# Dense units of the mixer's steps made in quarters of two contraction tiles, some of them between the score waves and ahead of the products with the values

## The chip, the cores and the metric

One core of a Trainium2 chip runs the whole program. The time is that of one execution on the device, in microseconds (us). TensorE is PE in the profile, VectorE DVE, ScalarE ACT, GpSimd POOL, and SyncE SP; SP issues every transfer (DMA) that is spoken of here.

## What is computed

The reference is one inference step of a two-layer decoder over 1024 prompt tokens and 32 tokens of 8 running sequences (1056 rows of 1024 numbers, fp32). In each layer

```
m = W_out [ retention | HGRN2 | sliding-window attention with sinks ](x W_in)
x = LayerNorm(ALPHA * x + m)
x = LayerNorm(ALPHA * x + W_down relu(W_up x)^2)
```

The prompt goes through the three groups of heads in chunks of 128 tokens. A chunk needs the state of the chunk before it (retention, HGRN2) and the keys and values of that chunk (window attention).

## The kernel before, in words

Every product with a weight is made as three matmuls (`three`): the operands are split into a high part (written by ACT as a cast) and a low part (raw minus high, by POOL or DVE), and high x high, high x low and low x high are added up in PSUM.

The mixer of a layer (`mix`) is a software pipeline of steps, one more than there are tiles of tokens. In step s the front part of chunk s (its scores and its window weights), the heads of chunk s-1 and the gates of chunk s+1 are worked on at once. Each engine has its own hand-written program; they meet at semaphores alone, and each engine does its instructions in the order in which they stand.

On PE a step (`mix_step`) is: transposes of the front part (`front_transposes`), the level products of the heads (`heads_weights`, among them the small product with the constant `sel` that DVE needs for `diag`; it waits for ACT's `s_kT` in `front_copies`), the places "a1" and "a2", the scores of wave A (`front_scores`, heads 0, 1, 4, 5), `front_ret`, the heads' outputs (`heads_out`), the place "b", the scores of wave B (they wait until DVE has taken wave A out of the same PSUM banks), the place "c", the transposes of the window weights of wave A (`window_weights`; they wait for the weights that ACT has normed), the gates' transposes, those of wave B, the place "d", the products with the values (`window_out`; they wait for ACT's copy of the transposed weights, `probT`), and the transposes of the heads before.

At a **place** stands dense work that has nothing to do with the step's chunk. There are 28 dense units in a layer's mixer: 20 *late units* (`late_unit`: a block of 128 columns of the input projection for the tokens from 640 on, 8 contraction tiles x 3 matmuls of 416 columns, and in the middle 4 transposes of the unit before) and 8 *out units* (`out_unit`: a block of 128 columns of the output projection for the first 512 tokens, 8 x 3 matmuls of 512 columns). `PLACES` says how many units stand at which place, and `units_at` which ones. All engines read this table: ACT copies a unit out of PSUM, splits the weights of the next ones (`split_late`, `split_wo`); POOL makes their low parts; SP loads the weights (`load_late`, `load_wo`) and stores late units (`store_late`).

SP's program of a step (`step` in its `mix`) is: its dense work for "a1" and "a2", the load of the heads' inputs two chunks ahead (`next_h`, which waits for DVE's gate of this step), in step 5 a copy of two caches from HBM to HBM, the load of the values of the next chunk (`next_v`), and then its dense work for "b", "c", "d" and "e". In step 4 the order is written out apart. `load_wo(2)` belongs to out unit 0 and waits until that unit is done; ACT casts it (`split_wo`) when out unit 1 has its turn, and behind this cast stand, on ACT, `front_copies` of the next step.

Of the kernel before, what the change touches and what calls it, by code (L numbers as in the profile page):

```python
# [19 lines left out]
KT = DM // P  # L20
# [24 lines left out]
UNITS_B = LATE * GROUPS_B  # L45
# [131 lines left out]

PLACES = {(-1, "p"): 2, (-1, "q"): 1, (0, "a1"): 2, (0, "a2"): 1, (0, "c"): 1, (0, "e"): 1}  # L180
PLACES |= {(s, x): 1 for s in (1, 2, 3, 4) for x in ("a1", "a2", "c")}
PLACES |= {(s, x): 1 for s in (5, 6, 7) for x in ("a1", "c")}
PLACES |= {(8, "a1"): 1, (8, "d"): 1}
assert sum(PLACES.values()) == UNITS_B + KT

LOW_BEFORE = {1: (4,), 2: (6,), 4: (9,)}
LOW_THEN = {0: (3,), 1: (5,), 2: (7,), 3: (8,)}
# [8 lines left out]
OUT_AFTER = {4: (0,), 5: (2,), 6: (4,), 7: (6,)}  # L196


def units_at(step, place):

    if (step, place) not in PLACES:
        return range(0), range(0)
    keys = list(PLACES)
    a = sum(PLACES[k] for k in keys[:keys.index((step, place))])
    b = a + PLACES[step, place]
    return range(min(a, UNITS_B), min(b, UNITS_B)), range(max(a - UNITS_B, 0), max(b - UNITS_B, 0))

PRODUCTS = (("W11", "U11"), ("S2", "T2"), ("W12", "U21"), ("S3", "T3"), ("S1", "T1"), ("W22", "T4"), ("S4", "U22"))
# [45 lines left out]
def build(nc, A):  # L262
    ctx = ExitStack()
    with ctx:
# [605 lines left out]
        def _(sp):  # L870
# [255 lines left out]
            def mix(l):  # L1126
# [29 lines left out]
                def step(s):  # L1156
                    if s == 7:
                        last_rows()
                    dense(s, "a1")
                    dense(s, "a2")  # L1160
                    if s == 4:
                        dense(s, "c")
                        load_wo(l, 0)
                        load_wo(l, 1)
                        store_late(l, UNITS_B - 1)
                        rows_stored(UNITS_B - 1)
                        next_v(5)
                    if s != 3 and s + 2 < TILES:
                        next_h(s + 2)
                    if s == 5:  # L1170
                        for name, src in (("s_swa_k", "cache_swa_k"), ("s_swa_v", "cache_swa_v")):
                            sp.dma_start(A[name][bass.ds(l, 1), :, 0:WIN - NL, :],
                                         A[src][bass.ds(l, 1), :, NL:WIN, :]).then_inc(cache_out, 16)
                    if s and s != 4 and s + 1 < TILES:
                        next_v(s + 1)
                    if s != 4:
                        for place in "bcde":
                            dense(s, place)
                    if s == 3:
                        rows_stored(LATE_FRONT)  # L1180
                        next_h(5)
# [177 lines left out]
        def _(pe):  # L1359
# [84 lines left out]
                                 hi[:, k, :], lo[:, k, :], k == 0, k == KT - 1)  # L1444
                last.then_inc(proj_ready, 1)

            def late_unit(l, v):
                (G, b), n = late_block(v), UNITS_B * l + v
                cols, tok = slice(b * P, b * P + P), slice(LATE_AT, TOK)
                if b == 0:  # L1450
# [3 lines left out]
                if v >= 2:  # L1454
                    pe.wait_ge(late_free, n - 1)
                hi, lo = wl_hi[G % 2], wl_lo[G % 2]
                for k in range(KT):
                    if k == KT // 2 and v:
                        late_turn(l, v - 1)
                    last = three(ps[:, 6 + v % 2, 0:LATE_W], hi[:, k, cols], lo[:, k, cols],  # L1460
                                 u_hi[:, k, tok], u_lo[:, k, tok], k == 0, k == KT - 1)
                last.then_inc(late_ready, 1)

            def late_turn(l, v):

# [31 lines left out]
            def mix(l):  # L1497
# [279 lines left out]
                    last.then_inc(cpe.step("T"), 1)  # L1777

                def dense(step, place):
                    late, out = units_at(step, place)  # L1780
                    for v in late:
                        late_unit(l, v)
                    for unit in out:
                        out_unit(l, unit, unit, slice(0, 512))

                def mix_step(step):
                    g, f, h = chunk_at(l, step + 1), chunk_at(l, step), chunk_at(l, step - 1)
# [41 lines left out]
                for step in range(TILES + 1):  # L1829
                    mix_step(step)  # L1830

            def out_unit(l, s, unit, tok):
                n, q = 24 * l + unit, s % 2
                if unit == s or unit % 2 == 0:
                    pe.wait_ge(wo_hi_done, 16 * l + s + 1)
                    pe.wait_ge(wo_lo_done, 16 * l + s + 1)
                if unit == 0:
# [7 lines left out]
                for k in range(KT):  # L1845
                    last = three(ps[:, bank, 0:tok.stop - tok.start], wo_hi[q][:, k, :], wo_lo[q][:, k, :],
                                 u_hi[:, k, tok], u_lo[:, k, tok], k == 0, k == KT - 1)
                last.then_inc(out_ready, 1)

            def attend_out(l):  # L1850

# [215 lines left out]
        def _(act):  # L2067
# [123 lines left out]
            def mix(l):  # L2191
# [116 lines left out]
                def dense(step, place):  # L2308
                    late, out = units_at(step, place)
                    for v in late:  # L2310
                        if v:
                            rows_late(l, v - 1)
                        flatten_late(l, v)
                        if v in HIGH_AT and (place != "c" or step == 0):
                            split_late(l, HIGH_AT[v])
                    for unit in out:
                        split_wo(l, unit + 1)
                        collect_out(l, unit, unit, slice(0, 512))

                def mix_step(step):  # L2320
                    g, f, h = chunk_at(l, step + 1), chunk_at(l, step), chunk_at(l, step - 1)
                    if f:
                        front_copies(f)
                        gates_out(f)
                    dense(step, "a1")
                    dense(step, "a2")
                    if f and not f.prompt:
                        decode_keys(f)
                    if f:
                        front_sum(f)  # L2330
                        front_levels(f)
                    if h:
                        heads_square(h)
                    if f and f.prompt:
                        window_exps(f, "A")
                    elif f:
                        decode_exps(f)
                    if h:
                        heads_root(h)
                    dense(step, "b")  # L2340
                    if f and f.prompt:
                        window_exps(f, "B")
                        window_norm(f, "A")
                        window_norm(f, "B")
                        window_weights(f)
                        if g:
                            gates_sigmoid(g)
                        if step < 5:
                            dense(step, "c")
                        dense(step, "d")  # L2350
                        window_high(f)
                    elif f:
                        dense(step, "d")
                        decode_window(f, h)
                    dense(step, "e")
# [6 lines left out]
                    for v in units_at(step, "c")[0]:  # L2362
                        if step and v in HIGH_AT:
                            split_late(l, HIGH_AT[v])
                    if f and f.prompt and step >= 5:
                        dense(step, "c")
                    if step == 4:
                        split_wo(l, 0)
                    if step == CHUNKS:
                        split_wo(l, KT + 1)  # L2370
# [1304 lines left out]
```

## Time and profile before

| | |
|---|---|
| three runs | 2514.05, 2516.49 and 2517.42 us, median 2516.49 |
| span of the profiled execution, first to last instruction | 2506.9 us |
| median of the runs less that span | 9.6 us |
| PE busy | 2387.4 us, 95% |
| DVE busy | 1635.6 us, 65% |
| POOL busy | 1104.0 us, 44% |
| ACT busy | 997.5 us, 40% |

For the profiled execution the page gives its span and no other time of its own. A share of busy time is a mean over stages with different limits. The mixer's steps are the stretches from about 200 to 500 us (layer 0) and from about 1430 to 1740 us (layer 1).

### The profile page before, as it was taken

To read this page: it belongs to the slowest core of one execution; us is meant where nothing else is said; L and a number is where in the kernel's file an instruction comes from. 1 tells how busy PE (TensorE), PEld (TensorE's weight loads), DVE (VectorE), ACT (ScalarE), POOL (GpSimd) and SP (SyncE) were. 2 spreads that over 40 slices of the span, in tenths; PEclk is the share of its full clock that TensorE was granted. 3 is DMA by queue.
4 is the path that set the end of the run, shared out by engine and by line. 5 is a ranking of instruction groups with operands and counts; after the bars stand their busy time and mean duration, and the time that the engine had idled before them with its cause. 6 is when DMAs were issued, how large, how long until landed. Compare 5 with 4: busy or idle time off the path is not lost. (4 is left out here: it accounts for less than half of the span.)

```text
span 2506.9 us, 44338 instructions
## 1 busy us (share of the span) xinstructions
PE 2387.4 (95%) x18022; PEld 2267.6 (90%) x18022; DVE 1635.6 (65%) x2556; ACT 997.5 (40%) x1819; POOL 1104.0 (44%) x1016
## 2 busy tenths in 40 slices
PE   8999988899999999999999999888999999999997
PEld 8997876698999999999999887767889999999997
DVE  3135888748855557878741367886587555587787
ACT  3237666444222233334432467663432222233333
POOL 0027767631555544344100477675324555443340
PEclk9999999899999999999999999998999999999999
DMA  5443323272233387577534523323713333965864
GB/s 186 157 150 110 94 82 95 58 220 81 78 104 105 110 284 270 172 266 270 192 136 137 175 93 97 89 79 93 207 58 103 103 103 103 321 230 183 290 232 163
DMA packets 299195, 380.98 MB, mean 152 GB/s; under 512 B 29296, under 2 KB 215088, under 8 KB 298960
## 3 DMA queue, kind: packets, MB, share of 16 engines
q1 hardware_dynamic: 298992, 378.14, 45.7%
q8 instruction: 143, 2.34, 0.4%
q14 instruction: 60, 0.49, 0.1%
HBM read 302.46 MB, written 77.66 MB: 152 GB/s over the span
## 5 line engine op out<-in xcount | busy, mean ns | idle before, releaser
L1365 PE MATMUL ps<-hid_hi,wd_hi 128*128 128x272 f32 (+1 forms) x1536 | 438.6, 286 | 7.3 <-DVE hid_lo L3230 7.2
L1367 PE MATMUL ps<-hid_hi,wd_lo 128*128 128x272 f32 (+1 forms) x1536 | 438.6, 286 | 0.0
L1366 PE MATMUL ps<-hid_lo,wd_hi 128*128 128x272 f32 (+1 forms) x1536 | 437.9, 285 | 0.0
L1365 PEld LDWEIGHTS ps<-hid_hi,wd_hi 128*128 128x128 f32 x1536 | 290.3, 189 | 8.1 <-issue 8.1
L1367 PEld LDWEIGHTS ps<-hid_hi,wd_lo 128*128 128x128 f32 x1536 | 290.4, 189 | 0.0
L1366 PEld LDWEIGHTS ps<-hid_lo,wd_hi 128*128 128x128 f32 x1536 | 289.7, 189 | 0.0
L3614 POOL TENSOR_TENSOR wd_lo<-wd_raw,wd_hi 128x2048 fp32r<-128x2048 f32 x38 | 180.6, 4754 | 241.3 <-ACT wd_hi L2418 241.3
L3584 POOL TENSOR_TENSOR wl_lo<-wl_raw,wl_hi 128x2048 fp32r<-128x2048 f32 x16 | 76.3, 4770 | 400.0 <-ACT wl_hi L2137 400.0
L3608 POOL TENSOR_TENSOR wq_lo_S<-ws,wq_hi_S 128x512 fp32r<-128x512 f32 x104 | 193.8, 1873 | 115.7 <-ACT wq_hi_S L2481 115.7
L1366 PE MATMUL ps<-wi_lo,u_hi 128*128 128x320 f32 x600 | 185.8, 310 | 0.0
L1367 PE MATMUL ps<-wi_hi,u_lo 128*128 128x320 f32 x600 | 185.0, 308 | 0.0
L1365 PE MATMUL ps<-wi_hi,u_hi 128*128 128x320 f32 x600 | 184.7, 308 | 0.0
L1365 PE MATMUL ps<-t_hi_T,wq_hi_S 128*128 128x256 f32 (+1 forms) x624 | 177.7, 285 | 1.7 <-issue 1.7
L3230 DVE TENSOR_TENSOR hid_lo<-hid_raw,hid_hi 128x2112 fp32r<-128x2112 f32 x32 | 123.8, 3874 | 84.5 <-ACT hid_hi L2430 84.5
L1366 PE MATMUL ps<-t_lo_T,wq_hi_S 128*128 128x256 f32 (+1 forms) x624 | 178.3, 286 | 0.0
L1367 PE MATMUL ps<-t_hi_T,wq_lo_S 128*128 128x256 f32 (+1 forms) x624 | 177.4, 284 | 0.0
L3608 POOL TENSOR_TENSOR wq_lo_W<-wq_raw,wq_hi_W 128x512 fp32r<-128x512 f32 x78 | 103.9, 1331 | 143.5 <-ACT wq_hi_W L2481 143.5
L2418 ACT CAST wd_hi<-wd_raw 128x2048 fp32r<-128x2048 f32 x38 | 72.6, 1911 | 212.7 <-DMA wd_raw<-in_w_down 97.1
L2692 DVE TENSOR_TENSOR wi_lo<-wi_raw,wi_hi 128x2560 fp32r<-128x2560 f32 x14 | 39.6, 2825 | 152.5 <-ACT wi_hi L2118 152.5
L1365 PE MATMUL ps<-u_hi,wo_hi 128*128 128x272 f32 (+1 forms) x384 | 130.1, 339 | 8.8 <-issue 7.4
L1367 PE MATMUL ps<-u_hi,wo_lo 128*128 128x272 f32 (+1 forms) x384 | 127.3, 332 | 0.0
L1366 PE MATMUL ps<-u_lo,wo_hi 128*128 128x272 f32 (+1 forms) x384 | 127.3, 332 | 0.0
(378 smaller groups left out, 7431.4 us busy)
## 6 DMA issues: line engine op xcount, KB each, us to landing
wd_raw<-in_w_down SPq DMA_DIRECT2D x54, 1024.0 KB, 5.4
hid_raw<-hidscr SPq DMA_DIRECT2D x48, 1056.0 KB, 7.7
wq_raw<-in_w_up SPq DMA_DIRECT2D x26, 1024.0 KB, 6.0
wl_raw<-in_w_in SPq DMA_DIRECT2D x20, 1024.0 KB, 5.2
wi_raw<-in_w_in SPq DMA_DIRECT2D x15, 1280.0 KB, 6.5
hidscr<-h SPq DMA_DIRECT2D x32, 544.0 KB, 8.1
t_keep<-hidscr SPq DMA_DIRECT2D x16, 1056.0 KB, 11.6
hidscr<-h SPq DMA_DIRECT2D x32, 512.0 KB, 7.1
```

What stands on the lines that cost most here:

```text
L1365: nc.tensor.matmul(out, a_hi, b_hi, start=start, stop=False, skip_group_check=shared)
L1366: nc.tensor.matmul(out, a_hi, b_lo, start=False, stop=False, skip_group_check=shared)
L1367: return nc.tensor.matmul(out, a_lo, b_hi, start=False, stop=stop, skip_group_check=shared)
L2418: copy(wd_part("hi", j), src).then_inc(wd_hi_done, 1)
L2692: v.tensor_tensor(wi_lo[q][:], wi_raw[:], wi_hi[q][:], ALU.subtract).then_inc(wi_lo_done, 1)
L3230: v.tensor_tensor(hid_lo[j][:], src, hid_hi[j][:], ALU.subtract).then_inc(hid_lo_done, 1)
L3584: g_.tensor_tensor(wl_lo[G % 2][:], wl_raw[G % 2][:], wl_hi[G % 2][:], ALU.subtract)\
L3608: g_.tensor_tensor(wq_lo[m][:], w_quarter(m), wq_hi[m][:], ALU.subtract).then_inc(wq_lo_done, 1)
L3614: g_.tensor_tensor(wd_part("lo", j), src, wd_part("hi", j), ALU.subtract).then_inc(wd_lo_done, 1)
```

## The change

The table counts quarters now: a quarter is two of a unit's eight contraction tiles (six matmuls). Steps -1, 0 and 8 keep their places. In steps 1, 3 and 4 the second unit of "a2" is cut: two quarters stay, two go to "b". In steps 1, 2, 3, 5, 6 and 7 the unit of "c" keeps three quarters there, and its last goes to "d". In steps 5, 6 and 7 the unit of "a1" keeps three quarters, and its last goes to "b". A unit's order, its matmuls and its PSUM bank are as before. ACT, SP and PE's signal that a unit is done go with the last quarter (`units_at`); ACT's split of the next out weights goes with the first (`units_begun`).

```diff
-PLACES = {(-1, "p"): 2, (-1, "q"): 1, (0, "a1"): 2, (0, "a2"): 1, (0, "c"): 1, (0, "e"): 1}
-PLACES |= {(s, x): 1 for s in (1, 2, 3, 4) for x in ("a1", "a2", "c")}
-PLACES |= {(s, x): 1 for s in (5, 6, 7) for x in ("a1", "c")}
-PLACES |= {(8, "a1"): 1, (8, "d"): 1}
-assert sum(PLACES.values()) == UNITS_B + KT
+QUARTERS = 4
+PLACES = {(-1, "p"): 8, (-1, "q"): 4, (0, "a1"): 8, (0, "a2"): 4, (0, "c"): 4, (0, "e"): 4}
+for _s in (1, 2, 3, 4):
+    PLACES |= {(_s, "a1"): 4, (_s, "a2"): 4 if _s == 2 else 2, (_s, "b"): 0 if _s == 2 else 2,
+               (_s, "c"): 4 if _s == 4 else 3, (_s, "d"): 0 if _s == 4 else 1}
+for _s in (5, 6, 7):
+    PLACES |= {(_s, "a1"): 3, (_s, "b"): 1, (_s, "c"): 3, (_s, "d"): 1}
+PLACES |= {(8, "a1"): 4, (8, "d"): 4}
...
-def units_at(step, place):
+def quarters_at(step, place):
...
+def units_with(step, place, quarter):
+
+    units = [q // QUARTERS for q in quarters_at(step, place) if q % QUARTERS == quarter]
+    return [u for u in units if u < UNITS_B], [u - UNITS_B for u in units if u >= UNITS_B]
+
+
+def units_begun(step, place):
+    return units_with(step, place, 0)
+
+
+def units_at(step, place):
+    return units_with(step, place, QUARTERS - 1)
...
@@ SP
                     if s == 4:
+                        dense(s, "b")
                         dense(s, "c")
...
@@ PE
-            def late_unit(l, v):
+            def late_unit(l, v, q):
...
-                for k in range(KT):
+                for k in range(2 * q, 2 * q + 2):
                     if k == KT // 2 and v:
                         late_turn(l, v - 1)
...
-                last.then_inc(late_ready, 1)
+                if q == QUARTERS - 1:
+                    last.then_inc(late_ready, 1)
...
                 def dense(step, place):
-                    late, out = units_at(step, place)
-                    for v in late:
-                        late_unit(l, v)
-                    for unit in out:
-                        out_unit(l, unit, unit, slice(0, 512))
+                    for at in quarters_at(step, place):
+                        unit, q = divmod(at, QUARTERS)
+                        if unit < UNITS_B:
+                            late_unit(l, unit, q)
+                        else:
+                            out_unit(l, unit - UNITS_B, unit - UNITS_B, slice(0, 512), (q,))
...
@@ ACT
-                        if v in HIGH_AT and (place != "c" or step == 0):
+                        if v in HIGH_AT and (place not in "cd" or step == 0):
                             split_late(l, HIGH_AT[v])
+                    for unit in units_begun(step, place)[1]:
+                        split_wo(l, unit + 1)
                     for unit in out:
-                        split_wo(l, unit + 1)
                         collect_out(l, unit, unit, slice(0, 512))
...
                         if step < 5:
                             dense(step, "c")
-                        dense(step, "d")
+                            dense(step, "d")
                         window_high(f)
...
                     if f and f.prompt and step >= 5:
                         dense(step, "c")
+                        dense(step, "d")
```

How this moves instructions is read from the order in which they stand in each engine's program. The first place is SP in step 5 of layer 0. `hb` and `rt` are the heads' inputs two chunks ahead, `hv` the values of the next chunk, `out_s_swa_k` and `out_s_swa_v` the two cache copies, and `wo_in_lo0` and `wo_in_lo1` the two buffers for the output weights, each filled by three transfers. Before:

```order
L963 DMA wo_in_lo0_216<-in_w_out 128x4x128
L965 DMA wo_in_lo0_216<-in_w_out 64x4x128 x2
L920 DMA hb1_222<-hscr 128x256
L920 DMA hb1_222<-hscr 128x768
L920 DMA hb1_222<-hscr 128x1024
L922 DMA rt1_225<-in_c_rope 128x48
L1172 DMA out_s_swa_k<-in_cache_swa_k 8x15872
L1172 DMA out_s_swa_v<-in_cache_swa_v 8x15872
L926 DMA hv0_221<-hscr 128x256 x2
L963 DMA wo_in_lo1_217<-in_w_out 128x4x128
L965 DMA wo_in_lo1_217<-in_w_out 64x4x128 x2
```

And of the change:

```order
L930 DMA hb1_222<-hscr 128x256
L930 DMA hb1_222<-hscr 128x768
L930 DMA hb1_222<-hscr 128x1024
L932 DMA rt1_225<-in_c_rope 128x48
L1183 DMA out_s_swa_k<-in_cache_swa_k 8x15872
L1183 DMA out_s_swa_v<-in_cache_swa_v 8x15872
L936 DMA hv0_221<-hscr 128x256 x2
L973 DMA wo_in_lo0_216<-in_w_out 128x4x128
L975 DMA wo_in_lo0_216<-in_w_out 64x4x128 x2
L973 DMA wo_in_lo1_217<-in_w_out 128x4x128
L975 DMA wo_in_lo1_217<-in_w_out 64x4x128 x2
```

The load of `wo_in_lo0`, which is `load_wo(2)`, has moved from ahead of the heads' inputs to behind them, the cache copies and the values: out unit 0 now ends at "b" and not at "a1".

The second place is PE in step 6 of layer 0, from the last product of the heads' outputs to the products with the values; the change cuts the unit behind the scores of wave B (L1580 before, L1592 now) and sets a quarter of the unit before it ahead of them. Before, ahead of the dense unit of "c", and behind that unit:

```order
L1650 MATMUL ps<-hv_223,g_kt 128x128 x2
L1580 MATMUL ps<-s_kT,s_qT 128x256 x4
L1365 MATMUL ps<-u_hi,wo_hi_213 128x512
...
L1367 MATMUL ps<-u_hi,wo_lo_215 128x512
L1361 MATMUL ps<-ident,prob 128x128 x8
L1361 MATMUL ps<-ident,hb_222 128x128 x4
L1361 MATMUL ps<-ident,prob 128x128 x8
L1734 MATMUL ps<-probT,s_v 64x512 x4
```

And of the change:

```order
L1662 MATMUL ps<-hv_223,g_kt 128x128 x2
L1376 MATMUL ps<-u_hi,wo_hi_212 128x512
...
L1378 MATMUL ps<-u_hi,wo_lo_214 128x512
L1592 MATMUL ps<-s_kT,s_qT 128x256 x4
L1376 MATMUL ps<-u_hi,wo_hi_213 128x512
...
L1372 MATMUL ps<-ident,prob 128x128 x8
L1376 MATMUL ps<-u_hi,wo_hi_213 128x512
...
L1378 MATMUL ps<-u_hi,wo_lo_215 128x512
L1746 MATMUL ps<-probT,s_v 64x512 x4
```

Six matmuls stand between the heads' outputs and wave B, eighteen behind wave B, and six between the last transposes and the products with the values.

## Rows read from the trace of the kernel before

**Rows 1.** Waits of PE, whole span: us in total, times, longest

```profile
PE ps L1361 <- ACT prob L2260: 20.7, 16, 2.7
PE ps L1734 <- ACT probT L2268: 18.6, 16, 1.2
...
PE ps L1580 <- DVE m L2854: 9.0, 8, 1.6
...
PE ps L1546 <- ACT s_kT L2220: 4.5, 2, 2.5
```

**Rows 2.** Timeline of PE, step 3 of layer 0: start, us, instruction, idle before it

```profile
304.98 1.13 PE L1580 MATMUL ps<-s_kT,s_qT 64*128 64x256 f32 x8
...
312.12 1.09 PE L1361 MATMUL ps<-ident,prob 128*128 128x128 f32 x8 [0.81 <-ACT prob L2260]
...
315.97 1.94 PE L1734 MATMUL ps<-probT,s_v 128*64 128x512 f32 x8 [1.16 <-ACT probT L2268]
```

**Rows 3.** Timeline of ACT, the same step

```profile
308.29 0.51 ACT L2253 ACTIVATE prob<-prob,nm 128x256 f32<-128x256 f32 x1 [1.14 <-DVE sk L2864]
...
310.38 3.29 ACT L2260 ACTIVATE prob<-prob,rden 128x256 f32<-128x256 f32 x8
...
314.85 1.07 ACT L2268 COPY probT<-ps 128x512 f32<-128x512 f32 x2 [0.28 <-PE ps L1361]
```

**Rows 4.** Waits of DVE from 392.8 to 425.2 us, step 6 of layer 0

```profile
DVE diag L2785 <- PE ps L1546: 2.0, 2, 1.0
DVE g_e L2745 <- ACT g_r L2198: 1.4, 1, 1.4
```

**Rows 5.** Timeline of PE, the same step

```profile
392.32 0.51 PE L1546 MATMUL ps<-const,g_p 128*128 128x2 f32 x4
...
399.78 1.13 PE L1580 MATMUL ps<-s_kT,s_qT 64*128 64x256 f32 x8
...
406.40 1.14 PE L1580 MATMUL ps<-s_kT,s_qT 64*128 64x256 f32 x8 [0.89 <-DVE m L2854]
```

**Rows 6.** Timeline of SP's issues, steps 5 and 6 of layer 0

```profile
381.00 1.28 SPq L920 DMA_DIRECT2D hb<-hscr  x3
...
382.80 0.81 SPq L1172 DMA_DIRECT2D out_s_swa_k<-in_cache_swa_k  x1
...
385.37 0.43 SPq L963 DMA_DIRECT2D wo_in_lo<-in_w_out  x1
385.84 3.19 SPq L965 DMA_DIRECT2D wo_in_lo<-in_w_out  x2
...
415.98 0.45 SPq L963 DMA_DIRECT2D wo_in_lo<-in_w_out  x1
```

**Rows 7.** Timeline of ACT at the ends of steps 5 and 6, layer 0, then of step 5, layer 1

```profile
389.78 1.03 ACT L2388 CAST wo_hi<-wo_in_lo 128x1024 fp32r<-128x1024 f32 x1
...
391.35 0.28 ACT L2220 COPY s_kT<-ps 128x128 f32<-128x128 f32 x1
...
394.13 1.05 ACT L2388 CAST wo_hi<-wo_in_lo 128x1024 fp32r<-128x1024 f32 x1 [0.17 <-DMA wo_in_lo<-in_w_out]
...
422.04 1.03 ACT L2388 CAST wo_hi<-wo_in_lo 128x1024 fp32r<-128x1024 f32 x1
...
1631.89 1.03 ACT L2388 CAST wo_hi<-wo_in_lo 128x1024 fp32r<-128x1024 f32 x1
...
1637.14 1.05 ACT L2388 CAST wo_hi<-wo_in_lo 128x1024 fp32r<-128x1024 f32 x1 [1.06 <-DMA wo_in_lo<-in_w_out]
```

**Rows 8.** Timeline of POOL, then of DVE: DVE's `hg_a` beside a split

```profile
359.00 2.36 POOL L3591 TENSOR_TENSOR wo_lo<-wo_in_lo,wo_hi 128x1024 fp32r<-128x1024 f32 x1 [6.20 <-ACT wo_hi L2388]
...
359.89 0.16 DVE L2785 COPY diag<-ps 128x4 f32<-128x4 f32 x1 [3.77 <-PE ps L1546]
360.09 1.82 DVE L2787 TENSOR_TENSOR hg_a<-ident,diag 128x512 f32<-128x512 f32 x1
...
393.06 0.80 DVE L2787 TENSOR_TENSOR hg_a<-ident,diag 128x512 f32<-128x512 f32 x1
```

More of the change, by code:

```diff
@@ L176 @@
 UP_INDEX = {u: i for i, u in enumerate(UNITS)}
-PLACES = {(-1, "p"): 2, (-1, "q"): 1, (0, "a1"): 2, (0, "a2"): 1, (0, "c"): 1, (0, "e"): 1}
-PLACES |= {(s, x): 1 for s in (1, 2, 3, 4) for x in ("a1", "a2", "c")}
-PLACES |= {(s, x): 1 for s in (5, 6, 7) for x in ("a1", "c")}
-PLACES |= {(8, "a1"): 1, (8, "d"): 1}
-assert sum(PLACES.values()) == UNITS_B + KT
+QUARTERS = 4
[6 more added lines that the diff above has]
+PLACES |= {(8, "a1"): 4, (8, "d"): 4}
+assert sum(PLACES.values()) == QUARTERS * (UNITS_B + KT)
 LOW_BEFORE = {1: (4,), 2: (6,), 4: (9,)}
@@ L196 @@
 OUT_AFTER = {4: (0,), 5: (2,), 6: (4,), 7: (6,)}
-def units_at(step, place):
+def quarters_at(step, place):
     if (step, place) not in PLACES:
-        return range(0), range(0)
+        return range(0)
     keys = list(PLACES)
     a = sum(PLACES[k] for k in keys[:keys.index((step, place))])
-    b = a + PLACES[step, place]
-    return range(min(a, UNITS_B), min(b, UNITS_B)), range(max(a - UNITS_B, 0), max(b - UNITS_B, 0))
+    return range(a, a + PLACES[step, place])
+def units_with(step, place, quarter):
[5 more added lines that the diff above has]
+    return units_with(step, place, QUARTERS - 1)
 PRODUCTS = (("W11", "U11"), ("S2", "T2"), ("W12", "U21"), ("S3", "T3"), ("S1", "T1"), ("W22", "T4"), ("S4", "U22"))
@@ L1445, in proj_unit @@
                 last.then_inc(proj_ready, 1)
-            def late_unit(l, v):
+            def late_unit(l, v, q):
                 (G, b), n = late_block(v), UNITS_B * l + v
                 cols, tok = slice(b * P, b * P + P), slice(LATE_AT, TOK)
-                if b == 0:
+                if b == 0 and q == 0:
                     pe.wait_ge(wl_hi_done, GROUPS_B * l + G + 1)
@@ L1830, in mix, with out_unit @@
                     mix_step(step)
-            def out_unit(l, s, unit, tok):
+            def out_unit(l, s, unit, tok, quarters=range(QUARTERS)):
                 n, q = 24 * l + unit, s % 2
-                if unit == s or unit % 2 == 0:
+                if quarters[0]:
+                    pass
+                elif unit == s or unit % 2 == 0:
                     pe.wait_ge(wo_hi_done, 16 * l + s + 1)
                     pe.wait_ge(wo_lo_done, 16 * l + s + 1)
-                if unit == 0:
+                if quarters[0]:
+                    pass
+                elif unit == 0:
                     pe.wait_ge(cd.sem, cd.at("lo", TILES * l + 3))
@@ L1844, in out_unit @@
                 bank = 6 + unit % 2 if unit < KT else 3 + (unit + 1) % 3
-                for k in range(KT):
+                for k in range(2 * quarters[0], 2 * quarters[-1] + 2):
                     last = three(ps[:, bank, 0:tok.stop - tok.start], wo_hi[q][:, k, :], wo_lo[q][:, k, :],
                                  u_hi[:, k, tok], u_lo[:, k, tok], k == 0, k == KT - 1)
-                last.then_inc(out_ready, 1)
+                if quarters[-1] == QUARTERS - 1:
+                    last.then_inc(out_ready, 1)
             def attend_out(l):
@@ L2361, in mix_step @@
                         gates_log(g)
-                    for v in units_at(step, "c")[0]:
-                        if step and v in HIGH_AT:
-                            split_late(l, HIGH_AT[v])
+                    for place in "cd":
+                        for v in units_at(step, place)[0]:
+                            if step and v in HIGH_AT:
+                                split_late(l, HIGH_AT[v])
                     if f and f.prompt and step >= 5:
                         dense(step, "c")
+                        dense(step, "d")
                     if step == 4:
```

2 lines of the change are left out of this document (1 added, 1 removed).

## The prediction

> **What bounds the kernel now.** I read the waits of PE first, since the change moves nothing but PE's dense work between PE's waits. Three of them stand where it moves work [rows 1]: 16 waits for the normed weights of wave A (20.7 us), 16 for ACT's copy of the transposed weights (18.6 us, 1.16 each) and 8 for DVE's hand on wave A (9.0 us). The question is whether a gap there is time that PE could save or slack that another engine's chain makes.
>
> In step 3, one of the steps where PE works nearly without a break, wave B's scores start at 304.98 and the products with the values at 315.97 [rows 2], 10.99 us apart. The ACT timeline shows what fills these 10.99 us: the exponentials of wave B wait for DVE's maxima until 308.29, the norming of wave A starts behind them at 310.38 (ACT keeps its written order), PE's transposes wait for it until 312.12, and the copy of wave B's transposes begins at 314.85 [rows 2, 3]. Each link waits for the one before, so this stretch is a chain of fixed length. PE puts one dense unit into it (about 5.2 us, from the end of wave B's scores to the wait at 312.12) and has two gaps, 0.81 and 1.16. A step is shortened only if more dense work enters this stretch, or if wave B's scores start earlier.
>
> In step 6 DVE sets the pace: it waits only twice for `diag` (1.0 each, the second already the next step's) and once for ACT's gate (1.4) in 32.4 us [rows 4]. Wave A's scores are made at 399.78, but DVE, still on its own work, hands the banks back only at 406.40 [rows 5]; between the two PE has spare time.
>
> **The change part by part.** PE makes the same matmuls, so nothing is added or removed but places.
>
> *The quarter moved from "c" to "d"* (steps 1, 2, 3, 5, 6, 7). It lasts about 5.2 / 4 = 1.3 us less its share of the four transposes, some 1.2, and covers the 1.16 gap ahead of the products with the values. But the same quarter is missing behind wave B's scores, inside the same chain: the wait at 312.12 grows from 0.81 to about 2.0, the transposes still start at 312.12, and the products with the values at 315.97. The gap moves 4 us forward and goes nowhere. Term: 0. The out units' quarter has 512 columns for 416, so 1.2 x 512/416 = 1.5 us against 1.16; what stands over, 0.3 us, is covered by the slack of the products in the steps that DVE paces.
>
> *The half unit from "a2" to "b"* (steps 1, 3, 4). Wave A's scores come some 2.4 us earlier; wave B's come at the same time, because the same matmuls stand ahead of them. DVE gets wave A earlier and then waits for wave B. Term: 0. ACT's three copies of that unit move behind the exponentials of wave A, where ACT has 1.14 us to spare before wave B [rows 3] and gets more, as wave A's exponentials come earlier. SP's loads of late weights move behind the loads for the next chunks, and are used a whole place or more later. Term: 0; if these copies were not covered, they would be on the chain of rows 3.
>
> *The quarter from "a1" to "b"* (steps 5, 6, 7). Wave A's scores come 1.5 us earlier, but DVE does not wait for them [rows 4]; the quarter fills PE's 0.89 ahead of wave B, which itself waits for DVE. Term: 0.
>
> *The load of the output weights in step 5.* This is where I see a cost. Out unit 0 now ends at "b". SP does its work for "b" behind the heads' inputs (issued at 381.00, when DVE's gate is there), the cache copies (382.80) and the values, so `load_wo(2)` goes out in the slot that `load_wo(3)` has now, 385.37 and 385.84, the second line with 3.19 us of issue [rows 6]. What was sent from that slot was there when ACT's cast of it began, after a wait, at 394.13 in layer 0 and 1637.14 in layer 1 [rows 7]. ACT wants the cast of `load_wo(2)` at 389.78 and at 1631.89 [rows 7]. So ACT stands still for 394.13 - 389.78 = 4.35 us, and 1637.14 - 1631.89 = 5.25 in layer 1. Behind this cast in ACT's queue are the copy of out unit 1 and `front_copies`, with `s_kT`; for `s_kT` waits PE's small product for `diag`, and for that waits DVE, which paces this step. `s_kT` is done at 391.63 now and the product starts at 392.32 [rows 5, 7]: 0.69 of slack. The loop thus grows by 4.35 - 0.69 = 3.66 and 5.25 - 0.69 = 4.56. The kernel has this wait already, one step earlier, where ACT's late `s_kT` costs PE 2.5 us [rows 1] and DVE's wait for `diag` becomes 3.77 [rows 8]. After it POOL's split runs beside DVE's `hg_a`: there `hg_a` took 1.82 and ended 0.55 behind POOL's end (359.00 + 2.36 to 360.09 + 1.82); alone it takes 0.80 [rows 8]. In step 6 the split, now right behind the late cast (395.18 and some 0.15), would end at 397.7, and `hg_a`, starting at 396.8, at 398.2 rather than 397.6: 0.6 more per layer. The other loads that move, as the next one into the slot at 415.98 [rows 6], have no cache copies ahead of them, and ACT's cast at 422.04 [rows 7] comes 6 us behind it: term 0.
>
> Bounds for this load, which the trace shows in that slot but not as the one that ACT waits for: at best it lands before 389.78 + 0.69 and costs nothing; at worst it is there as late as the next one's issue, 3.19 us further per layer. I take the slot's own landing, since queue, bytes ahead and time of issue are the same.
>
> From a page: DMA: Bandwidth & Descriptors (Trainium skill), section Bandwidth, measured 341 GB/s for a transfer of 1 MB. By that, as an estimate, some 1.8 MB of copies, values and weights sent from 382.80 would be in by about 388, before ACT wants them, and the sum would be 0 instead of what follows. The row of this slot speaks against it.
>
> **Sum.** 3.66 + 4.56 + 2 x 0.6 = 9.4 us. Against the profiled execution: 2506.9 + 9.4 = 2516.3 of span. The median of the three runs is 9.6 above that span; the difference carries over: 2516.5 + 9.4 = **2525.9 us**, 0.37% slower.
>
> **The rivals.** *Faster: PE's gaps are the bound after all.* If the wait for wave A's weights followed PE's earlier work instead of the chain of rows 3, the quarters would save 12 x 1.16 = 13.9 us at "d" and some 6.8 at "b" in steps 5 to 7 (six of the eight waits for DVE, 9.0 x 6/8). That is 20.7, or 11.3 with the late load taken off: about 2496 to 2505. It decides wherever ACT's norming can start before 310.38. For it: PE has the largest busy time of the table. Against it: in rows 2 and 3 every link starts on the one before. Chance 0.11. The Trainium skill, Perfetto Trace Analysis, section Identifying the Most-Contended Engine, says to find the engine with the highest occupancy and improve that one first; by occupancy over the span this would be PE, and filling its gaps should pay. The stretch of rows 4, where DVE hardly waits, does not follow that rule.
>
> *No change: the load is there in time, or the loop has slack I do not see.* Then all terms are 0: 2516.5, within 5 us. For it: most loads of these weights are not waited for. Against: the two waits in rows 7 end on this very slot. Chance 0.18.
>
> *Slower still: the late load is later.* Two loads now go out back to back behind the caches; if the first is held as long as the second's issue takes (3.19 us, rows 6), ACT stands 3.2 us longer per layer: 2525.9 + 6.4 = 2532. It decides if the cast begins after 394.13. Chance 0.08.
>
> **How the numbers follow.** My forecast has 0.63, and a range of its own from 2521 (half of the two stalls) to 2530. About 0.2%, 5 us, is what a measurement of this kernel can tell from no change. The forecast is nearly all beyond that, with 0.02 within it: slower 0.61 + 0.08 = 0.69, within 0.20, faster 0.11. The range for 8 in 10 takes in the case without change but for its lower edge, and stops short of the latest load: 2514 to 2531.
>
> **What would show it.** Right: the wait of ACT's cast for `wo_in_lo` grows by 9 to 10 us in all, with two waits of 4 to 5.5 us; PE's wait for `s_kT` goes from 4.5 to about 12 us in four waits, two of them near 3.7 and 4.6; DVE's wait for `diag` in step 6 is near 5 us. PE's 12 waits for `probT` in steps 1, 2, 3, 5, 6, 7 are gone, and its waits for the normed weights are up by about as much, 1.2 each. The steps 1 to 3 keep their length. Wrong: if wave A's transposes start sooner behind wave B's scores than 7.14 us (312.12 - 304.98), the chain was not fixed; if ACT's cast in step 6 does not wait, the slot's landing was not the load's.

## The result, and the profile after

The changed kernel took 2530.87 us (median of 4 runs, 2526.96 to 2534.33), the kernel before beside it 2515.27 (median of 4, 2510.63 to 2517.42): a ratio of 1.0059, 95% interval 1.0045 to 1.0072. It is 15.6 us slower. The two profiled executions lie 18.8 us apart (spans 2525.7 and 2506.9). The changed kernel's took 2527.52 us, 1.8 more than its span; with the same 1.8 that of before would have taken 2508.7 (an estimate), less than any of its four runs, so the traces show a little more than the medians, and most of the 9.6 us that the prediction carried over is the difference between two executions. L1372 and L1376 to L1378 are now PE's transposes and dense matmuls, L1558 the small product for `diag`, L1592 the scores, L1746 the products with the values ("window_out"). "TA" and "TB" are the transposes of waves A and B; a step's length is taken from one window_out to the next.

Busy times of the page of the changed kernel:

```profile
PE 2405.4 (95%) x18022; PEld 2283.5 (90%) x18022; DVE 1635.4 (65%) x2556; ACT 996.4 (39%) x1819; POOL 1104.6 (44%) x1016
```

DVE, ACT and POOL are busy as long as before. PE has the same number of instructions and is busy 18.0 us longer (2387.4 before): its matmuls have become slower, as the clock below shows. The waits of PE, against [rows 1] (us in total, times, longest):

```profile
PE ps L1372 <- ACT prob L2278: 32.9, 16, 3.9
PE ps L1558 <- ACT s_kT L2238: 11.1, 4, 3.6
...
PE ps L1592 <- DVE m L2875: 5.8, 5, 1.7
...
PE ps L1746 <- ACT probT L2286: 4.6, 4, 1.2
```

Twelve of the 16 waits for `probT` are gone, 14.0 us. The waits of TA have grown by 12.2 and those for `s_kT` by 6.6, in two new waits. Two things are to be read, then: where the `s_kT` waits come from, and why PE is slower. For the second, the mean granted clock by stretch (busy time of each engine with its instructions, clock, DMA share, GB/s), first of the kernel before in the two mixers, then of the changed one:

```profile
200.00:470.00 270.00, 241.21 (x1494) 198.47 (x1496) 214.62 (x611) 178.20 (x436) 191.67 (x315) 1.00 0.30 90
...
1430.00:1720.00 290.00, 260.40 (x1595) 214.40 (x1593) 226.22 (x650) 188.94 (x463) 207.11 (x334) 0.99 0.30 92
```

```profile
200.00:470.00 270.00, 242.26 (x1444) 199.66 (x1443) 209.93 (x601) 175.31 (x433) 192.03 (x315) 0.96 0.31 91
...
1430.00:1720.00 290.00, 256.38 (x1517) 212.56 (x1516) 219.52 (x635) 185.97 (x459) 200.38 (x326) 0.96 0.31 93
```

The clock went from 1.00 and 0.99 to 0.96 in the mixers; in the three stretches around them (0 to 200, 470 to 1430, 1720 to 2500 us) it is 1.00, 0.99 and 0.99 in both kernels. The place is seen in step 3 of layer 0, the step of [rows 2]:

```profile
308.20 1.13 PE L1592 MATMUL ps<-s_kT,s_qT 64*128 64x256 f32 x8
...
315.61 1.29 PE L1372 MATMUL ps<-ident,prob 128*128 128x128 f32 x8 [2.23 <-ACT prob L2278]
316.69 1.06 PE L1372 MATMUL ps<-ident,hb 128*128 128x128 f32 x4
317.55 1.91 PE L1372 MATMUL ps<-ident,prob 128*128 128x128 f32 x8
319.11 0.70 PE L1376 MATMUL ps<-u_hi,wl_hi 128*128 128x416 f32 x1
319.61 0.43 PE L1377 MATMUL ps<-u_lo,wl_hi 128*128 128x416 f32 x1
...
320.73 0.65 PE L1746 MATMUL ps<-probT,s_v 128*64 128x512 f32 x2
```

and in the clock of the same stretch (the column ahead of the last two):

```profile
312.00:314.00 2.00, 1.38 (x9) 1.03 (x6) 0.78 (x5) 2.00 (x10) 1.76 (x5) 1.00 0.86 283
314.00:316.00 2.00, 0.39 (x4) 0.40 (x5) 1.93 (x5) 2.00 (x6) 1.84 (x4) 1.00 0.00 0
316.00:318.00 2.00, 2.00 (x14) 2.00 (x13) 0.97 (x5) 2.00 (x4) 1.84 (x5) 0.59 0.00 0
318.00:320.00 2.00, 2.00 (x10) 1.98 (x9) 1.87 (x7) 0.55 (x3) 0.96 (x2) 0.56 0.00 0
320.00:322.00 2.00, 2.00 (x11) 0.93 (x11) 0.36 (x2) 1.94 (x7) 0.00 (x0) 1.00 0.00 0
```

From wave B to TA it is 7.41 us (7.14 before): up to there the chain has about the length that the prediction gave it. PE waits 2.23 us for TA where it waited 0.81. Behind this wait the granted clock falls to 0.59 and 0.56 on the mean, PE being for most of the time at 1.2 instead of 2.4 GHz, and is back at 1.00 from 320 on. The eight transposes of TB take 1.91 us instead of 1.09, and from TA to window_out it is 5.12 us instead of 3.85. This stretch is 5.1 to 5.4 us long in eight of the twelve steps with a d quarter, and 3.85 to 4.0 in the other four, where the clock holds. The prediction had priced the longer wait and had not asked what PE's speed would be after it.

The late load is where it was foreseen. SP's issues in step 5 of layer 0:

```profile
386.41 0.80 SPq L1183 DMA_DIRECT2D out_s_swa_k<-in_cache_swa_k  x1
...
388.93 0.53 SPq L973 DMA_DIRECT2D wo_in_lo<-in_w_out  x1
389.50 1.41 SPq L975 DMA_DIRECT2D wo_in_lo<-in_w_out  x2
```

ACT's cast of it and the copy behind it, in layer 0, and the cast in layer 1:

```profile
397.92 1.04 ACT L2409 CAST wo_hi<-wo_in_lo 128x1024 fp32r<-128x1024 f32 x1 [3.00 <-DMA wo_in_lo<-in_w_out]
...
399.50 0.28 ACT L2238 COPY s_kT<-ps 128x128 f32<-128x128 f32 x1
...
1650.13 1.04 ACT L2409 CAST wo_hi<-wo_in_lo 128x1024 fp32r<-128x1024 f32 x1 [3.90 <-DMA wo_in_lo<-in_w_out]
```

PE's product for `diag` in both layers:

```profile
399.83 0.61 PE L1558 MATMUL ps<-const,g_p 128*128 128x2 f32 x4 [2.31 <-ACT s_kT L2238]
...
1652.05 1.01 PE L1558 MATMUL ps<-const,g_p 128*128 128x2 f32 x4 [3.61 <-ACT s_kT L2238]
```

With window_out at 389.88 and 1642.77, this product comes 9.95 and 9.28 us behind it; before it was 6.18 (392.32 in [rows 5], window_out 386.14) and 6.17. That is 3.77 and 3.11 us, 6.9 together. Something that the prediction did not price follows: the clock falls behind this wait of PE too. In layer 0, where the product starts at 399.83:

```profile
400.00:402.00 2.00, 2.00 (x17) 2.00 (x18) 1.49 (x2) 1.94 (x4) 1.46 (x1) 0.92 0.00 0
402.00:404.00 2.00, 2.00 (x6) 1.52 (x6) 1.90 (x4) 1.06 (x2) 0.86 (x1) 0.50 0.04 8
```

### The profile page after: what moved, and what is told of

Its sections match the earlier page's. It is cut to its first block and busy times, and to the rows that moved or that the text cites. A ratio compares the mean times of both kernels' runs of the same rounds, so it can differ in the third digit from the quotient of the medians.

```text
span 2525.7 us, 44338 instructions
## 1 busy us (share of the span) xinstructions
PE 2405.4 (95%) x18022; PEld 2283.5 (90%) x18022; DVE 1635.4 (65%) x2556; ACT 996.4 (39%) x1819; POOL 1104.6 (44%) x1016
## 5 line engine op out<-in xcount | busy, mean ns | idle before, releaser
L1376 PE MATMUL ps<-hid_hi,wd_hi 128*128 128x272 f32 (+1 forms) x1536 | 438.6, 286 | 7.1 <-DVE hid_lo L3251 7.1
L1378 PE MATMUL ps<-hid_hi,wd_lo 128*128 128x272 f32 (+1 forms) x1536 | 438.6, 286 | 0.0
L1376 PEld LDWEIGHTS ps<-hid_hi,wd_hi 128*128 128x128 f32 x1536 | 290.3, 189 | 7.9 <-issue 7.9
L1378 PEld LDWEIGHTS ps<-hid_hi,wd_lo 128*128 128x128 f32 x1536 | 290.4, 189 | 0.0
L1378 PE MATMUL ps<-wi_hi,u_lo 128*128 128x320 f32 x600 | 185.4, 309 | 0.0
L1376 PE MATMUL ps<-wi_hi,u_hi 128*128 128x320 f32 x600 | 185.0, 308 | 0.0
L1376 PE MATMUL ps<-t_hi_T,wq_hi_S 128*128 128x256 f32 (+1 forms) x624 | 177.7, 285 | 1.7 <-issue 1.7
L1378 PE MATMUL ps<-t_hi_T,wq_lo_S 128*128 128x256 f32 (+1 forms) x624 | 177.4, 284 | 0.0
L1376 PE MATMUL ps<-u_hi,wo_hi 128*128 128x272 f32 (+1 forms) x384 | 133.1, 347 | 8.6 <-issue 7.1
L1378 PE MATMUL ps<-u_hi,wo_lo 128*128 128x272 f32 (+1 forms) x384 | 128.4, 334 | 0.0
```

Of the source, the lines that this page charges most:

```text
L1376: nc.tensor.matmul(out, a_hi, b_hi, start=start, stop=False, skip_group_check=shared)
L1378: return nc.tensor.matmul(out, a_lo, b_hi, start=False, stop=stop, skip_group_check=shared)
```

## Experiments

Theory 1 is the late load, worth about 7 us. Theory 2: taking a quarter out of c lengthens the gap ahead of the transposes, PE's clock falls behind that gap, and TA to window_out grows. The rivals stand with each run. Times are medians, with the kernel before on the same chip (2516.60 us for `e1` to `e4`, 2515.29 for `e5` to `e8`, 2516.62 for `e9`).

**The load put back** (`e1`, the changed kernel with SP's old order in steps 5 to 7):

```diff
                     dense(s, "a2")
+                    if s >= 5:
+                        dense(s, "b")
...
-                        for place in "bcde":
+                        for place in "cde" if s >= 5 else "bcde":
```

> The changed kernel, with one thing put back: SP issues the third load of the output weights (step 5) ahead of the loads of the next chunks and of the caches again, as the kernel before did. Theory 1 (late load: that load, queued behind the caches, holds the diagonal product of step 6): the stretch from window_out to the diagonal product in step 6 goes from 9.95 us (layer 0) and 9.28 (layer 1) back to about 6.2, about 7 us less in all, 2524 us against 2531. Theory 2 (the longer gap ahead of TA lets PE's clock fall over the transposes and the d quarter) is untouched by this edit, so TA to window_out stays at 5.1 to 5.4 us in most steps and the kernel stays about 9 us above the kernel before. Rival (the late split of the output weights on ACT or POOL, not the transfer, holds step 6): no change, 2531 us.

Measured: 2523.75 us, ratio 1.0028 (1.0014 to 1.0041). The product for `diag` is back at 5.50 and 5.51 us behind window_out, PE's wait for `s_kT` at 4.6 us in two waits. TA to window_out is still 5.07 to 5.49 us in eleven of the twelve steps with a d quarter. (The profiled execution, 2531.46 us, is the slowest of the eight.) Theory 1 holds, and about half of the loss is not the load.

**The load alone** (`e7`, the kernel before with only this load late):

```diff
                     for unit in out:
-                        load_wo(l, unit + 2)
+                        if (s, place) != (5, "a1") or again:
+                            load_wo(l, unit + 2)
...
                         next_v(s + 1)
+                    if s == 5:
+                        dense(s, "a1", True)
```

> The kernel before with only the third load of the output weights, in step 5, issued behind the loads of the next chunk and the caches; the dense units stay whole and where they were. Theory 1: the stretch from window_out of step 5 to the diagonal product of step 6 goes from 6.2 us to 9.5 in both layers, 6 to 8 us above the kernel before, 2523 to 2525 us against 2516.6. Rival (the load alone is hidden, it took the later start of the unit as well): 2516.6 us.

Measured: 2521.75 us, ratio 1.0029 (1.0017 to 1.0041), 6.5 us slower. PE's `diag` product in layer 0 and layer 1, with window_out at 387.04 and 1637.18:

```profile
397.35 1.01 PE L1549 MATMUL ps<-const,g_p 128*128 128x2 f32 x4 [3.97 <-ACT s_kT L2223]
...
1647.68 0.61 PE L1549 MATMUL ps<-const,g_p 128*128 128x2 f32 x4 [1.94 <-ACT s_kT L2223]
```

10.31 and 10.50 us, 0.8 to 1 more than expected, though the whole is inside the 6 to 8 us. The 4.13 and 4.33 us by which the product comes later are not the price: steps 5 and 6 together take 5.45 us more than before in layer 0 and 2.31 in layer 1. In layer 1 this stretch is 8.42, 8.65 and 8.95 us in `e4`, `e5` and `e9` too, where the load has its old place, with step 5 the shorter; ACT waits there for POOL (1.93 to 2.75 us for `g_qe` in these four runs, 0.23 before). In layer 0 the clock adds to it (the third last column):

```profile
396.00:400.00 4.00, 2.65 (x12) 2.65 (x13) 1.53 (x3) 3.94 (x9) 2.36 (x1) 0.52 0.02 6
400.00:404.00 4.00, 4.00 (x16) 3.38 (x15) 3.79 (x9) 0.57 (x1) 3.35 (x3) 0.63 0.01 2
```

From the product to the scores of wave A, with a dense unit in between, it is 10.17 us for 7.46 before. The dense units stand where they were, so the place in SP's queue suffices: the unit that ends later is not needed for this cost.

**c whole again** (`e2`, the changed kernel without d; b and the late load stay):

```diff
-               (_s, "c"): 4 if _s == 4 else 3, (_s, "d"): 0 if _s == 4 else 1}
+               (_s, "c"): 4, (_s, "d"): 0}
...
-    PLACES |= {(_s, "a1"): 3, (_s, "b"): 1, (_s, "c"): 3, (_s, "d"): 1}
+    PLACES |= {(_s, "a1"): 3, (_s, "b"): 1, (_s, "c"): 4, (_s, "d"): 0}
```

> The changed kernel with c made whole again (four quarters in c, none in d) in every step; the quarters moved to b and the late load stay. Theory 2: the clock over TA, TB and window_out is back at 1.00, TA to window_out is 3.85 us in every step, the wait of TA back under 1 us, about 11 us less than the changed kernel: 2520 us, of which the 7 us above the kernel before are the late load (theory 1). Rival of the prediction's working (the chain from wave B to window_out has a fixed length, so that c and d cost nothing): no change against the changed kernel, 2531 us.

Measured: 2525.01 us, ratio 1.0032 (1.0020 to 1.0044). The gain is there but is about 7 us and not 11. TA to window_out is 3.85 us in 15 of 16 steps. The 11 us were the excess of those stretches alone. In step 5, where the load is still late, part of it is lost again: PE's waits for `s_kT` come to 12.5 us for 11.1, and step 5 of layer 0 itself is 0.97 us longer without d (35.74 against 34.77). And in step 2 of layer 1 the clock falls here too, behind a wait of 2.71 us, as it does in the kernel before behind 2.73. The rival, no change, falls.

**d alone** (`e3`, the kernel before with the changed kernel's code for quarters, c cut to three of them and one in d):

```diff
+    PLACES |= {(_s, "a1"): 4, (_s, "a2"): 4, (_s, "b"): 0,
+               (_s, "c"): 4 if _s == 4 else 3, (_s, "d"): 0 if _s == 4 else 1}
+for _s in (5, 6, 7):
+    PLACES |= {(_s, "a1"): 4, (_s, "b"): 0, (_s, "c"): 3, (_s, "d"): 1}
```

> The kernel before with only the last quarter of c moved to d in steps 1 to 3 and 5 to 7, nothing in b. Theory 2: the transposes wait 2 us instead of 0.8, the clock falls in most steps, TA to window_out goes from 3.85 to 5.1 or more there: 8 to 12 us above the kernel before, 2523 to 2527 us. The prediction's term (0): 2515 us. In step 5 the load of the output weights has its old place in SP's queue, so the diagonal product of step 6 stays at 6.2 us behind window_out by theory 1.

Measured: 2523.01 us, ratio 1.0029 (1.0017 to 1.0040), 6.4 us slower, a little under the 8 to 12 foreseen and far from the 0 of the prediction. Step 2 of layer 1 in its timeline, then the clock:

```profile
1528.46 1.09 PE L1372 MATMUL ps<-ident,prob 128*128 128x128 f32 x8 [3.87 <-ACT prob L2278]
...
1530.07 1.97 PE L1372 MATMUL ps<-ident,prob 128*128 128x128 f32 x8
1531.69 0.69 PE L1376 MATMUL ps<-u_hi,wl_hi 128*128 128x416 f32 x1
...
1533.70 0.65 PE L1746 MATMUL ps<-probT,s_v 128*64 128x512 f32 x2
```

```profile
1526.00:1528.00 2.00, 0.00 (x0) 0.00 (x0) 1.12 (x3) 2.00 (x9) 1.76 (x5) 1.00 0.00 0
1528.00:1530.00 2.00, 1.53 (x12) 1.29 (x12) 1.67 (x6) 2.00 (x7) 1.84 (x5) 0.95 0.00 0
1530.00:1532.00 2.00, 1.99 (x10) 1.94 (x10) 1.81 (x6) 0.91 (x2) 1.84 (x5) 0.50 0.00 0
```

PE stands still, starts at full speed (TA in 1.09 us) and is at 0.50 from TB on: here the clock falls when PE is already at work again, so the wait itself does not look slow. Not every such wait is followed by a fall. Of the waits of TA over 1.9 us, 8 of 9 were in the changed kernel and 9 of 12 here; of the 16 waits of the kernel before, all under 1.4 but for two of 2.7, one was, that of 2.73 in step 2 of layer 1:

```profile
1519.38 1.97 PE L1361 MATMUL ps<-ident,prob 128*128 128x128 f32 x8 [2.73 <-ACT prob L2260]
...
1524.35 1.94 PE L1734 MATMUL ps<-probT,s_v 128*64 128x512 f32 x8 [1.16 <-ACT probT L2268]
```

```profile
1520.00:1524.00 4.00, 3.19 (x19) 2.95 (x17) 2.34 (x8) 2.71 (x6) 3.61 (x8) 0.71 0.24 83
```

That step has no d quarter, and from TA to window_out it is 4.97 us for 3.85 in the other fifteen. So the fall costs this stretch 1.1 us without any work in d.

**b alone** (`e4`: c whole as in `e2`, the load early as in `e1`).

> The quarters in b alone: c whole, nothing in d, and the third load of the output weights in its old place in SP's queue. Theories 1 and 2 together leave nothing over: within 3 us of the kernel before, 2512 to 2518 us. Rival (moving quarters to b costs by itself, through wave B that comes later or through the unit that ACT finishes between the waves): over 2520 us. Rival for a gain (quarters in b fill gaps of PE between the waves): under 2512 us.

Measured: 2517.34 us, ratio 1.0005 (0.9996 to 1.0015). Neither rival: the quarters in b cost and bring nothing in the whole that can be told from no change. At their place they do cost a little: in steps 1 and 3, wave B to TA is 7.40 to 7.43 us here, in `e2` and in the changed kernel, and 7.14 in `e3` and before. With this the parts add up: 0.29% for the load alone, 0.29% for d alone and 0.05% for b make 0.63%, against 0.59% (0.45 to 0.72) for all of them.

**The gap filled** (`e6`, the changed kernel with work added behind c in steps 1 to 3):

```diff
+                    for k in range(24):
+                        nc.tensor.matmul(ps[:, 6 + v % 2, LATE_W:512], wl_hi[G % 2][:, k % KT, b * P:b * P + P],
+                                         u_hi[:, k % KT, LATE_AT:LATE_AT + 512 - LATE_W],
+                                         start=True, stop=True, skip_group_check=True)
```

> The changed kernel with 24 products of 96 columns more behind c in steps 1 to 3, written to columns that nothing reads: work that is added, about 1.2 us of it, in the gap ahead of the transposes. Theory 2: the wait of TA falls to about 1 us in steps 1 and 3, the clock stays at 1.00 over the transposes and d, TA to window_out is 3.85 us there instead of 5.1 to 5.2; four or five stretches by 1.3 us, 5 to 6.5 us less than the changed kernel although PE does more: about 2525 us against 2531. Rival (the clock falls in d for what d itself does): no change or, if the added products run longer than the gap, slower: 2531 to 2535 us.

The added products write to the bank in which a late unit is being summed, and this kernel does not make the reference's sums; its time alone is read. Measured: 2527.95 us, ratio 1.0052 (1.0039 to 1.0066). Step 3 of layer 1, in which the changed kernel had waited 2.23 us and taken 5.11 us from TA to window_out, and its clock:

```profile
1567.18 2.77 PE L1802 MATMUL ps<-u_hi,wl_hi 128*128 128x96 f32 x24
...
1569.80 1.07 PE L1372 MATMUL ps<-ident,prob 128*128 128x128 f32 x8
...
1571.19 1.09 PE L1372 MATMUL ps<-ident,prob 128*128 128x128 f32 x8
...
1573.45 1.94 PE L1746 MATMUL ps<-probT,s_v 128*64 128x512 f32 x8
```

```profile
1570.00:1572.00 2.00, 2.00 (x19) 1.88 (x18) 1.29 (x6) 2.00 (x4) 1.84 (x5) 1.00 0.00 0
1572.00:1574.00 2.00, 1.97 (x13) 1.33 (x13) 1.90 (x6) 1.68 (x5) 0.88 (x2) 1.00 0.00 0
```

The same d quarter, without the gap ahead of it, runs at 1.00: 3.65 us. In five of the six steps with the added work this stretch is 3.64 to 3.86 us long. In the sixth, step 2 of layer 0, the clock falls all the same, behind a wait of only 1.23 us, and it is 4.97. The added work was twice as long as meant (2.77 us for 1.2) and ran over the gap, and yet steps 1 to 3 are 4.7 us shorter in all than in the changed kernel (110.46 and 109.74 us against 112.19 and 112.70). Of the whole execution the medians keep only some 2 us, and the intervals of the two ratios overlap. So the run shows at its place that d runs at full clock in most steps once the gap is filled, and one step in which it did not; by its total it shows nothing.

**The quarter taken from ahead of the chain instead of from c** (`e5`):

```diff
-    PLACES |= {(_s, "a1"): 4, (_s, "a2"): 4 if _s == 2 else 2, (_s, "b"): 0 if _s == 2 else 2,
-               (_s, "c"): 4 if _s == 4 else 3, (_s, "d"): 0 if _s == 4 else 1}
+    PLACES |= {(_s, "a1"): 4, (_s, "a2"): 3 if _s in (1, 3) else 4, (_s, "b"): 0,
+               (_s, "c"): 4, (_s, "d"): 1 if _s in (1, 3) else 0}
```

with steps 5 to 7 as in the kernel before, and ACT's copies of the unit that now ends at the head of c between its two waves.

> A quarter for d that is taken from a2 rather than from c: in steps 1 and 3 the last quarter of a2 goes to the head of c, c stays four quarters long and its last quarter goes to d; the other steps are as in the kernel before. Theory 2 (it is the work taken out of c that costs, since the gap ahead of the transposes grows to 2 us or more and the clock falls behind it): the wait of TA stays at about 1 us, the clock at 1.00, TA to window_out at 3.85 us with d in place of the wait for probT, and wave B comes about 1.2 us earlier in four steps: 4 to 5 us under the kernel before, 2511 to 2513 us against 2516. Rival (the d quarter ahead of window_out costs wherever it comes from): 2516 us or over, with TA to window_out over 5 us in these steps.

Measured: 2512.04 us, ratio 0.9985 (0.9976 to 0.9995), the first version under the kernel before, by 3.2 us for the 4 to 5 expected. The profiled execution, 2517.27 us, is the slowest of its eleven; places are read from it, not its length. Step 3 of layer 0, beside [rows 2]:

```profile
304.91 1.14 PE L1592 MATMUL ps<-s_kT,s_qT 64*128 64x256 f32 x8
...
312.05 1.09 PE L1372 MATMUL ps<-ident,prob 128*128 128x128 f32 x8 [0.22 <-ACT prob L2278]
...
314.49 0.43 PE L1376 MATMUL ps<-u_hi,wl_hi 128*128 128x416 f32 x1
...
315.90 1.51 PE L1746 MATMUL ps<-probT,s_v 128*64 128x512 f32 x6
```

Wave B to window_out is 10.99 us as before, with five quarters in it instead of four and no gap ahead of window_out; steps 1 and 3 of layer 0 take 37.20 and 33.05 us instead of 38.35 and 34.50. In layer 1 step 1 is as short, but step 3 is 34.43 us for 34.20: the clock fell in step 2, behind that step's wait of 2.71 us, and is still at 0.50 from 1532 to 1534, behind window_out.

**The same in steps 5 to 7 too** (`e8`: `e5` with a1 three, c four, d one there, and SP's work for c ahead of the next chunks).

> The same as the fuller chain in steps 1 and 3, and in steps 5 to 7 as well: a1 three quarters, c four, d one, with SP's issue of the load of the output weights for the unit that now ends at the head of c kept ahead of the next chunks. Theory 2: wave B about 1.2 us earlier in ten steps, window_out no later behind it: 10 to 12 us under the kernel before, 2505 to 2507 us. Rival 1 (in steps 5 to 7 other waits set the step, the diagonal product of the next step above all, which the output weights of the unit that ends later delay): 2511 to 2516 us. Rival 2 (d costs wherever its quarter comes from): over 2520 us.

Measured: 2511.86 us, ratio 0.9989 (0.9979 to 1.0000): no more than `e5`. Rival 1 is right in that other waits set these steps, and wrong in which. PE's scores of wave B in step 6 of layer 0, against the wait of 0.89 in [rows 5]:

```profile
406.91 1.44 PE L1594 MATMUL ps<-s_kT,s_qT 64*128 64x256 f32 x8 [2.84 <-DVE m L2881]
```

PE arrives earlier and waits for DVE, as [rows 4] said of these steps. What the run does show is that ten d quarters cost nothing here: the twelve of `e3`, taken from c, cost 6.4 us.

**Step 2 as well, with ACT's split of the late weights moved behind window_out** (`e9`, from `e5`):

```diff
-LOW_BEFORE = {1: (4,), 2: (6,), 4: (9,)}
-LOW_THEN = {0: (3,), 1: (5,), 2: (7,), 3: (8,)}
+LOW_BEFORE = {1: (4,), 2: (6,), 3: (7,), 4: (9,)}
+LOW_THEN = {0: (3,), 1: (5,), 3: (8,)}
```

> The fuller chain of steps 1 and 3 (a quarter from a2 to the head of c, the last of c in d) in step 2 too, where the unit that ends there makes ACT split the next late weights (1.9 us) ahead of wave A's exponentials; the split now goes behind window_out, and POOL's low part of it to the start of step 3. Theory 2: in step 2 the wait of TA falls from 2.7 us to under 1 and the clock no longer falls there, wave B to TA goes from 9.04 us to about 7.1, and window_out waits for nothing: 2 to 3 us less per layer than with steps 1 and 3 alone, 2506 to 2508 us against 2515. Rival (the late split holds the first dense unit of step 3 through its high and low halves): step 3 longer by what step 2 gains, 2512 us or over.

Measured: 2513.98 us, ratio 0.9992 (0.9981 to 1.0002). Step 2 of layer 0 falls from 36.25 us (before) to 33.47 with the clock at 1.00, and step 3 grows from 34.50 to 37.87 us. POOL's split and PE's first dense matmul of step 3:

```profile
283.20 4.52 POOL L3609 TENSOR_TENSOR wl_lo<-wl_raw,wl_hi 128x2048 fp32r<-128x2048 f32 x1 [3.04 <-ACT wl_hi L2155]
```

```profile
287.83 0.43 PE L1376 MATMUL ps<-u_hi,wl_hi 128*128 128x416 f32 x1 [2.21 <-issue]
```

PE starts 0.1 us behind POOL's end (287.72); the profile names no releaser, but in the program this unit's first matmul waits for this low part. The rival is right, the gain is given back one step later.

## Why the prediction was right, and where not

The sign was right, and 2530.87 lies in the range of 2514 to 2531, by 0.13 us, and 5 us above the 2525.9 forecast. That it lies inside is luck: by the ratio, from the 2516.49 that the prediction started from, it would be 2531.3. The sum had one term; the loss has two of about equal size.

- **The late load, 9.4 us foreseen:** the mechanism is right in every link (SP's slot, ACT's cast, `s_kT`, `diag`), and `e7` shows it alone at 6.5 us. The landing taken from [rows 7] fits in both layers, if it is counted from TA of step 5: the slot's load was cast 11.84 and 12.74 us behind it before, and `load_wo(2)` is now, 12.04 and 12.64. What was over-sized is ACT's wait for it, 3.00 and 3.90 us for 4.35 and 5.25, since ACT was not there as early as the prediction took it: in layer 0 it had stood 1.96 us for POOL's `g_qe` (0.25 before), and in layer 1 window_out itself was 1.4 us late by the clock. The two losses overlap there, and `diag` comes 3.77 and 3.11 us later for 3.66 and 4.56. The fall of the clock behind PE's wait for `s_kT` was not in the sum. The term of `hg_a` beside POOL's split was sized about right in step 6 of layer 0 (1.34 us for 0.80 before, 0.6 foreseen) and too large in layer 1 (0.92 for 0.80).
- **The quarter from "c" to "d", 0 foreseen:** this is the step that failed. The argument "the transposes still start at 312.12, and the products with the values at 315.97" holds up to the transposes, but for the 0.27 us that b adds: wave B to TA is 7.41 for 7.14, and the wait grows by 1.4 us for the 1.2 said. It fails between TA and window_out, which was taken as fixed while PE's own matmuls are a link of it, at a speed that was read at full clock. `e3` measures the term at 6.4 us, and `e2` at about 7 from the other side.
- **The quarters in "b", 0 foreseen:** `e4` says 0.05%, with no change inside its interval; the 0.27 us in steps 1 and 3 are below what its total can show.
- **The rivals.** "Faster" rested on TA's wait following PE's work; it followed ACT's chain, as [rows 3] said. "No change" falls with `e7`. "Slower still", 2532, came near the number by another mechanism: the load did not land later than its slot. By DMA: Bandwidth & Descriptors (the Trainium skill), section Bandwidth, the load would have been in before ACT wanted it (the figure is for transfers from HBM to SBUF, and the two cache copies go from HBM to HBM). The casts at 397.92 and 1650.13, behind waits of 3.00 and 3.90 us, do not agree. TensorE: Matmul & The Clock Gate (the Trainium skill), Part 1, says that the clock depends on how busy PE has lately been. The rows of step 3 agree, with 0.59 and 0.56 behind a wait of 2.23.
- **What was to show it.** "The steps 1 to 3 keep their length" was the test that failed: in layer 0 they became 40.01, 36.10 and 36.08 us for 38.35, 36.25 and 34.50. Step 2, the one of the three in which the clock held, kept its length. Of the waits, those for `probT` and for the normed weights moved as foreseen and PE's for `s_kT` came to 11.1 us for about 12, but ACT's for `wo_in_lo` grew by 6.3 us (12.8 for 6.5) and not by 9 to 10.

## What to carry over

A gap of PE inside another engine's chain is not free to be moved: joined to a neighbouring gap it was in most steps followed by a fall of the clock (8 of 9 waits over 1.9 us in the changed kernel, 9 of 12 in `e3`), and then the matmuls behind it are on the chain at half speed. If a gap is to be filled, take the work from ahead of the chain, not from the gap beside it (`e5` and `e8`, with four and ten quarters in d, gained about 3 us each; `e3`, with twelve, lost 6). And when a unit ends later, follow every load that waits for it past what its queue issues in between.

## What the runs showed of the hardware

Of the 50 waits of TA over 1.9 us in the eleven traces, 38 were followed by PE at 1.2 GHz. In step 2 of layer 1 of `e3` the fall came when PE was already at work again (0.95, then 0.50); behind the late load in `e7` it came ahead of that (0.52 from 396 to 400, PE's first matmul at 397.35). It does not come every time: of six waits of 3.8 us in step 2 (the changed kernel, `e1`, `e3`), five were followed by a fall and one (layer 0 of the changed kernel) by 1.00, while in `e6` one wait of 1.23 us was followed by a fall. What decides between them is open. `e3`'s twelve runs lie between 2516.85 and 2530.34 us, and the 25 of the kernel before beside it between 2511.42 and 2522.55; that the falls make this scatter is not shown.
